# Hybrid MLA, S5 and Hyena layer on 8 cores: the third Hyena product and the gate product move around the key factors, and one transfer writes the rotated key part

## What was changed

TensorE: hyena_in(2) moves ahead of key_factors; the gate product moves from behind hyena_in(2) to directly behind key_factors and uses bank 4 for bank 2; to_tokens(0) and to_tokens(1) follow it. VectorE: the low half of the third Hyena chunk moves ahead of the diagonal tiles kdg, and kdg moves behind the tap passes of channel block 0. ScalarE: the high half of the fourth chunk is made in step 1, ahead of the copies of the transposes. The four DMAs of krA become one with a broadcast source, issued behind the copy of qF (before: ahead of the first copies of V), and the key tiles become slices of one tensor.

```diff
-        kT2 = [[r(f"kT{i}_{j}", [QK, KEYS]) for j in range(2)] for i in range(2)]
+        kT4 = r("kT", [QK, 4, KEYS])
+        kT2 = [[kT4[:, 2 * i + j, :] for j in range(2)] for i in range(2)]
...
             hyena_in(1)
+            hyena_in(2)
             key_factors()
+            pe.wait_ge(s["ho"], 1)
+            gate(0, 4)
             to_tokens(0)
-            for n in range(2, 8):
+            to_tokens(1)
+            for n in range(3, 8):
                 hyena_in(n)
-                if n == 2:
-                    pe.wait_ge(s["ho"], 1)
-                    gate(0, 2)
...
-            pe.wait_ge(ld["krT"], 16 * 4)
+            pe.wait_ge(ld["krT"], 16)
...
                 if n == 1:
                     act.wait_ge(ld["uch"], 16 * KT)
                     copy(uch2[:, :, :, :], ...).then_inc(s["uch2"], 1)
+                    split_to(begin["hyin"] + 3)
                 if n == 2:
                     act.wait_ge(s["lam"], 1)
-                    gate_out(0, 2)
+                    gate_out(0, 4)
...
                 if n == 7:
                     load(cld[:, :, :, :], a["s5_c"], "s5out")
-                    act.wait_ge(s["krs"], 1)
-                    for pair in kT2:
-                        for t in pair:
-                            load(t[NOPE:QK, :], krA[:, :], "krT")
                     values_out(0, 3)
                     wait(act, ends["qF"])
                     copy(qF[:, :, :]...).then_inc(bank_free[5], 1)
                     wait(act, taken["qF"])
                     act.drain().then_inc(s["qF"], 1)
+                    act.wait_ge(s["krs"], 1)
+                    load(kT4[NOPE:QK, :, :], krA[:, :].unsqueeze(1).to_broadcast([ROPE, 4, KEYS]), "krT")
                     keys_even(0)
...
             refine(*(rs[:, 1, i, 0:KT] for i in range(1, 6)))
-            for t in range(KT):
-                ins = (dve if t else after()).tensor_scalar(kdg[:, t * P:(t + 1) * P], ident, rs[:, 1, 5, t:t + 1], None, ALU.mult)
-            ins.then_inc(s["kdg"], 1)
+            split_to(begin["hyin"] + 2)
...
                 f = vf[n]
+                if n == 0:
+                    for t in range(KT):
+                        ins = dve.tensor_scalar(kdg[:, t * P:(t + 1) * P], ident, rs[:, 1, 5, t:t + 1], None, ALU.mult)
+                    ins.then_inc(s["kdg"], 1)
...
                 if n == 0:
-                    split_to(begin["hyin"] + 2)
                     keys_out()
```

## The computation

```python
zx = hx @ w_in          # 512 tokens: attention latents, S5, Hyena, gates
zc = hc @ w_in[:, :OFF_HY]   # 256 context tokens
# keys: normalised latent, up-projected, beside one rotary part that all 8 heads share
kv = (rmsnorm(z[..., OFF_CKV:OFF_KR], kv_norm) @ w_ukv).reshape(b, n, HEADS, NOPE + V)
k  = concat([kv[..., :NOPE], broadcast(apply_rope(z[..., OFF_KR:OFF_S5]))], -1)
# Hyena: three-tap convolution along the tokens, then two gated long convolutions
u = short_conv(z_hy, conv_w, conv_b)
v, g1, g2 = split(u, 3)
# gates
gates = sigmoid(z[..., OFF_GATE:])
```

## Where the time went without the edit

| | us |
|---|---|
| time, median of 3 runs | 558.85 (558.69 to 559.76) |
| the profiled execution's own time | 559.62 |
| its span, slowest core (core 1) | 557.8 |
| spans of the 8 cores | 547.3 to 557.8 |
| granted clock of TensorE, core 1 | 0.934 |
| TensorE busy | 461.6 (83%) |
| VectorE busy | 274.4 (49%) |
| ScalarE busy | 158.5 (28%) |

### Its profile

The page is one execution under the profiler, slowest core; times in us unless marked ns, Lnnn a source line. Parts: engine busy times, 40 slices in busy tenths (PEclk is TensorE's granted clock), DMA queues, the critical chain, the costliest instruction groups (busy, mean ns, idle before and its releaser), DMA issues.

```text
span 557.8 us, 7678 instructions; the slowest of 8 cores (547.3 to 557.8 us)
## 1 busy us (share of the span) xinstructions
PE 461.6 (83%) x2689; PEld 293.8 (53%) x2689; DVE 274.4 (49%) x586; ACT 158.5 (28%) x248; POOL 164.6 (30%) x246
## 2 busy tenths in 40 slices
PE   0368889995999979888888977969999977599994
PEld 0235567874588634346663545538677762233331
DVE  3468585158144664241788964373382783200102
ACT  3534533143333427423664001111020110210210
POOL 0000005983000003888447877600422400000000
PEclk9989989997999989988899977989999997999998
DMA  8996558831653222734065993399966399999991
GB/s 229 333 331 235 135 140 183 106 76 38 171 187 81 92 66 76 212 110 153 1 155 197 315 315 96 109 303 331 334 230 231 109 295 298 352 328 330 328 413 34
DMA packets 39538, 112.39 MB, mean 201 GB/s; under 512 B 2537, under 2 KB 13545, under 8 KB 36172
## 3 DMA queue, kind: packets, MB, share of 16 engines
q1 hardware_dynamic: 35168, 102.64, 57.2%
q10 hardware_dynamic: 4332, 9.26, 7.1%
HBM read 109.66 MB, written 0.26 MB: 197 GB/s over the span
## 4 chain that ended last, share of the span: by engine, by line
PE 61%; DVE 20%; DMA 5%; ACT 4%; issue 4%; POOLq 1%; POOL 1%; ACTq 1%; DVEq 1%; SPq 0%
PE PS L568 16%; PE PS L926 7%; PE PS L561 5%; PE PS L562 5%; PE PS L563 5%; DMA xc<-in_xc 3%; PE PS L1111 2%; DVE sz L1671 2%; DMA plain<-in_ada_w 2%; PE PS L997 2%; PE PS L1000 2%; DVE PS L1671 2%; PE PS L831 1%; PE PS L885 1%; DVE wlo L1674 1%
## 5 line engine op out<-in xcount | busy, mean ns | idle before, releaser
L568 PE MATMUL PS<-late_plain,mT 128*64 128x512 f32 (+1 forms) x184 | 38.8, 580 | 0.8 <-ACTq L1619 0.8
L1674 DVE TENSOR_TENSOR wlo<-raw,whi 128x1024 fp32r<-128x1024 f32 (+1 forms) x14 | 17.3, 1238 | 36.3 <-ACT whi L1229 35.6
L561 PE MATMUL PS<-h_hi,whi 128*128 128x512 f32 x80 | 33.1, 414 | 0.0
L926 PE MATMUL PS<-tw,fw 128*128 128x256 f32 x128 | 31.3, 400 | 1.4 <-POOLq L2400 1.4
L562 PE MATMUL PS<-h_lo,whi 128*128 128x512 f32 x80 | 32.2, 403 | 0.0
L563 PE MATMUL PS<-h_hi,wlo 128*128 128x512 f32 x80 | 32.1, 401 | 0.0
L926 PE MATMUL PS<-vtok,fw 128*128 128x256 f32 x128 | 30.3, 387 | 0.0
L2395 POOL TENSOR_TENSOR sd<-tw 128x512 f32<-128x512 f32 x8 | 10.1, 1265 | 66.0 <-DVEq L2089 65.7
L926 PEld LDWEIGHTS PS<-tw,fw 128*128 128x128 f32 x128 | 25.2, 200 | 7.9 <-POOLq L2400 2.4
L1671 DVE TENSOR_TENSOR tw<-PS,plain 128x512 f32<-128x512 f32 x16 | 11.1, 691 | 36.8 <-PE PS L1000 36.8
L2257 POOL TENSOR_TENSOR lpr<-lt 128x288 f32<-128x288 f32 x1 | 1.3, 1255 | 87.9 <-DVE ho L1804 87.9
(11 more groups left out here) (382 smaller groups left out, 1055.6 us busy)
## 6 DMA issues: line engine op xcount, KB each, us to landing
plain<-in_ada_w SPq DMA_DIRECT2D x16, 1024.0 KB, 11.6
plain<-in_w_in SPq DMA_DIRECT2D x15, 1024.0 KB, 9.2
late_plain<-in_ffn_w_gu SPq DMA_DIRECT2D x13, 1024.0 KB, 19.0
plain<-in_ada_first SPq DMA_DIRECT2D x8, 1024.0 KB, 20.2
late_plain<-in_ffn_w_down SPq DMA_DIRECT2D x8, 1024.0 KB, 22.5
raw<-in_w_in SPq DMA_DIRECT2D x12, 512.0 KB, 6.2
late_plain<-in_ffn_w_gu SPq DMA_DIRECT2D x6, 768.0 KB, 18.4
plain<-in_window SPq DMA_DIRECT2D x4, 1024.0 KB, 10.5
```

Source lines behind the costliest of these rows:

```text
L561: pe.matmul(o, w[0], x[0], start=first, stop=False)
L568: ins = pe.matmul(PS[half(hf), 512 * b:512 * b + n], x, w[hf], start=first, stop=last)
L926: ins = pe.matmul(bank(b, HC, i * HC), fw[:, i, k, js], x(k), start=(k == 0), stop=(k == 1))
L1674: return after().tensor_tensor(o, x, hi_.bitcast(F32), ALU.subtract)
```

## Expected

TensorE's waits of 1.75 and 5.60 us for VectorE, and the slow clock behind them, were taken as the bound. Gain 5.85 + 2.7 = 8.5 us, less some 0.5, transfer 0: 558.85 - 8.0 = 550.9 us, range 547.5 to 555.0.

## On the chip

New time over old: 0.9862, so faster.

The changed kernel took 552.99 us, median of four runs (550.05, 550.64, 555.33 and 599.79 us), against 558.89 us before, now also a median of four. In some executions, as in that of 599.79 us, the cores of a die run at a lower granted clock, and the ratios of this document leave such runs out. The ratio is 0.9862, 95% interval 0.9814 to 0.9911, which is 0.9862 x 558.89 = 551.2 us, or 7.7 us less (5.0 to 10.4).

The account below looks back on a forecast made before the run.

Parts of the forecast that it names:

- The waits: TensorE ahead of the key factors and the first transposes: 7.35 us of waits become one of about 1.5 us.
- The clock: Behind the idle stretch, 134 to 144 us: granted clock 0.73 on average, 2.7 us of lost full-speed work come back.
- The sum in the front: TensorE's stretch around key factors and first transposes: 5.85 us of waits plus 2.7 us of slow clock, 8.5 us gained.
- The gate as cover: Gate product behind the key factors: its 7.09 us cover VectorE's remaining work for both transposes.
- How much reaches the end: Everything behind is paced by TensorE: nearly all of 8.5 us reaches the end, less some 0.5 us.
- The transfer, counted as 0: Single krA transfer: about 2 us of issue off ScalarE's queue, but TensorE's wait before q_rows ends with qnT; gain 0.
- its way to the other side: Before the scores: single transfer lands 20 us after issue, TensorE stands over 11 us, kernel about 562 us; slower 0.05.

## Review

### Why the prediction was right

The main cause of the measured gain is that TensorE no longer stands idle for VectorE's key and Hyena work, and so doesn't lose its full clock behind that idle time. The front, from the first matmul of the key squares to the first of the chunk reordering (chunk_order), took the median of the eight cores 36.7 us before and 28.7 after. With the new order alone, and the four transfers as before, it took 28.6; with the single transfer alone 37.0.

- **The waits.** Forecast: 7.35 us of waits (1.75 before the key factors, 5.60 before the first transposes) become one of about 1.5. Measured on the slowest core: one of 0.89 us, 0.6 us on the good side. The forecast took the low half of the third weight chunk at its old 2.11 us, and on this core it took 1.23 us in its new place. On another core it took 2.25 us, and there the wait was 1.54 us, as forecast. Why it takes the one or the other was not examined.
- **The clock.** Forecast: 2.7 us lost at a granted clock of 0.73 come back. The mechanism held: with 22 unread matmuls laid into the gap of the old kernel the clock stayed at 1.00 and the stretch took 2.6 us less, with nothing else changed. The rule of the Trainium skill, TensorE: Matmul & The Clock Gate, section "HAM oscillation — how this bites in real kernels", that long waits between stretches of matmuls send the engine back to the slow clock, so that work should be arranged to keep it busy, agrees with this.
- **The sum in the front.** Forecast 8.5 us, measured 8.0 on the median core. The forecast was read from core 1, which spent 38.1 us there before, among the slowest; the median core spent 36.7 and had less to give: the two waits were 7.3 to 7.4 us on three cores and 6.1 on the other five. A single core's row was taken for all.
- **The gate as cover.** Forecast: its 7.09 us hide what VectorE still owes to both transposes. They follow the gate with no wait. Putting kdg back ahead of the low half, and leaving TensorE's order as changed, gave back 6.3 of the 8.0 us, so TensorE's order alone is worth 1.7 us there. VectorE's order alone was not run.
- **How much reaches the end.** Forecast: nearly all, 8.0. Measured by ratio 7.7 us (interval 5.0 to 10.4). Behind the front the program runs in step: 34.6 us in both kernels on the median core up to the swap of the rotary part. The median of the eight spans fell from 551.8 to 546.3 us in the profiled executions, and was 543.4 us in each of the two faster runs, so one execution shows less of the gain than the others.
- **The transfer, counted as 0.** This step missed on one core. For the gain side it was right: TensorE's wait within the value products (V) went, and its wait ahead of the query product (q_rows) grew from 1.8 to 4.2 us, as that one ends with the query latent (qnT) on VectorE, and the single transfer alone made no established difference (ratio 0.9885, interval 0.9759 to 1.0011). But the transfer landed 7.4 to 11.0 us after its issue, where each of the four had taken 3.3 to 4.7. On the core with 11.0 us TensorE waited 2.06 us more and ran the scores in 4.50 us instead of 2.80, 3.8 us in all. That core set the 555.33 us of the profiled run, where two others took 550.05 and 550.64. The forecast named this as its way to the other side, but with a landing after 20 us and a wait of over 11, and gave its small form no place in the sum.

That the late landing makes the full change slower than the new order alone is not shown: the two ratios' intervals overlap (0.9814 to 0.9911 and 0.9626 to 0.9917), and with the transfer alone no core waited more than 0.52 us for it. Nor was the transfer tried at its old place in the queue.

### What to carry to other kernels

Where TensorE waits for another engine, order both programs together: give that engine's short job first (here 1.2 us for the next product's operands, ahead of 3.5 us for the tiles), and lay a product that needs nothing from it over the long one. Price such a wait with the slow clock behind it; here that was a third of the gain in the front, and a few unread matmuls in the gap are a cheap test of it. When several small transfers become one, compare its landing with the slack of its reader on every core, and not only the issue time that is saved.

### What the runs showed of the hardware

The clock went with TensorE's idle time. Around and behind waits of 0.80 and 0.89 us the granted clock stayed at 1.00; from 126 to 134 us, around and behind a wait of 4.62 us, it was 0.57; behind 0.20 us (after the filling matmuls) it was 1.00. Shorter waits that stood close together cost it too: behind waits of 0.96 and 2.06 us with 1.03 us of matmuls between them it was 0.62 (core 5 after, 212.5 to 217 us), and behind 1.91 and 2.10 us with 1.15 between them 0.54 (core 1 before, 206.4 to 211.4 us).

One transfer of 384 KB between parts of the on-chip memory took 7.4 to 11.0 us to land after one issue of 0.67 us, and four of 96 KB 3.3 to 4.7 us each after issues of 0.60. In the changed kernel SyncE issued a weight load of 1,024 KB 0.67 us ahead of it, on core 5 (200.83 and 201.50); before, the four went out at 199.71 to 202.19 and the load at 209.31, on core 1. On core 5 that load took 8.9 us to land beside the single transfer, and 5.0 before. That the two share the DMA engines would fit this. The Trainium skill, DMA: Bandwidth & Descriptors, section "Queues, rings and completion order", says that each DMA engine takes turns between the queues that have work for it. But on core 0 the load went out 0.66 us ahead as well (197.36 and 198.02), and the transfer landed in 7.4 us, so the order of the two does not by itself explain the 11.0. No run here separates the sharing from the transfer's own size.

The cores of one execution differ by 10.5 us before and 15.9 after, more than the change is worth. Far behind the change, from 226 us on, TensorE waits for chunks of ada_w for 0 to 5.4 us by core before and for 0.4 to 5.3 us after. On core 1 it is 5.4 and 5.3 us, on core 5 2.2 and 4.5, and on core 3 5.1 and 1.2, so these waits spread the cores in both kernels, and nothing here ties them to the change.
